# The first two MLP weight pieces issued ahead of x tiles 4 and 5, without a wait

## The diff under test

In SyncE's order, pieces 0 and 1 (`ww`) move in front of x tiles 4 and 5 (`xx`), right behind the second half of the pooling weights (`y`); and the wait for that half's landing ahead of piece 0 is gone. Pieces 2 and 3 have no wait of their own, and piece 4 still waits for the landing of piece 1. The orders of the other engines stay as they were.

```diff
     "sp": {
-        1: ["xyxyxxyxxwwwwywxxxwwwwwsxwwxxxwwwwxxxxxlPOPoOPoOPoO"],
+        1: ["xyxyxxywwxxwwywxxxwwwwwsxwwxxxwwwwxxxxxlPOPoOPoOPoO"],
     },
...
             elif kind == "piece":
                 k = C.before["st", s]
-                if k == 0:
-                    e.wait_ge(in_wpool[1], 16)
                 if k == 4:
                     e.wait_ge(in_first[1], 16)
                 if k >= 10:
```

## The computation

```python
def sqrelu_mlp(h, w_up, w_down):
    a = jax.nn.relu(h @ w_up)
    return (a * a) @ w_down

def pool_mixer(h, hist, pos0, w_pool, pool_scale):
    ...   # d: trailing-window mean minus token, windows 2, 4, 8, 16 by channel group
    out = jnp.einsum('blgc,gcd->blgd', d, w_pool).reshape(bsz, L, D_MODEL)
    return out * pool_scale, u[:, N - POOL_STATE:]

for i in range(DEPTH):
    h = rmsnorm(x, norm_mix[i])
    ...   # dx from pool_mixer (i = 0) or conv_mixer (i = 1)
    x = x + dx
    x = x + sqrelu_mlp(rmsnorm(x, norm_mlp[i]), w_up[i], w_down[i])
```

## Baseline

| what | value |
|---|---|
| time, median of 3 runs | 1289.45 us (1289.13 to 1290.36) |
| time of the profiled execution | 1290.1 us |
| its span, slowest core | 1288.6 us |
| spans of the 8 cores | 1284.7 to 1288.6 us |
| PE busy | 1247.9 us (97%) |
| DVE, ACT, POOL busy | 774.3, 582.4, 499.4 us |
| mean granted TensorE clock | 0.996 to 0.999 |

### Its profile

The page is one execution under the profiler, slowest core; times in us unless marked ns, Lnnn a source line. Parts: engine busy times, 40 slices in busy tenths (PEclk is TensorE's granted clock), DMA queues, the critical chain, the costliest instruction groups (busy, mean ns, idle before and its releaser), DMA issues.

```text
span 1288.6 us, 27574 instructions; the slowest of 8 cores (1284.7 to 1288.6 us)
## 1 busy us (share of the span) xinstructions
PE 1247.9 (97%) x8506; PEld 807.1 (63%) x8648; DVE 774.3 (60%) x1244; ACT 582.4 (45%) x1167; POOL 499.4 (39%) x674
## 2 busy tenths in 40 slices
PE   5999999999999999999999999999999999999996
PEld 3665657666766676654545444666666666666664
DVE  5777534554555445468888777555464555555667
ACT  6785544334333466642222235733333333334665
POOL 4626555433542321145556512445355424520000
PEclk9999999999999999999999999999999999999999
DMA  8852455354351621344434512854643343522122
GB/s 227 266 180 65 131 189 180 123 160 147 124 158 64 196 53 34 65 118 140 152 124 130 183 36 45 172 147 141 214 137 119 104 169 127 157 90 98 75 91 115
DMA packets 101355, 168.95 MB, mean 131 GB/s; under 512 B 43432, under 2 KB 68776, under 8 KB 101216
## 3 DMA queue, kind: packets, MB, share of 16 engines
q1 hardware_dynamic: 101214, 167.18, 42.2%
q10 hardware_dynamic: 2, 0.00, 0.0%
HBM read 122.21 MB, written 35.48 MB: 122 GB/s over the span
## 4 chain that ended last, share of the span: by engine, by line
PE 90%; ACT 4%; issue 2%; DVE 2%; DMA 1%; POOL 0%; SPq 0%; ACTq 0%; DVEq 0%; POOLq 0%
PE ps L1072 33%; PE ps L1094 28%; PE ps L1168 14%; PE ps L1119 4%; PE ps L1107 4%; PE ps L1179 4%; ACT junk L1197 1%; PE ps L1044 1%; DMA wpf<-w_pool 1%; ACT relu L1251 1%; ACT aT L1262 1%; PE ps L1057 1%; PE ps L1023 0%; PE ps L1132 0%; ACT sd L1200 0%
## 5 line engine op out<-in xcount | busy, mean ns | idle before, releaser
L1422 DVE TENSOR_TENSOR X<-ps,X 128x512 f32<-128x512 f32 x441 | 304.4, 691 | 346.1 <-PE ps L1094 345.8
L1072 PE MATMUL ps<-hT,ring 128*128 128x256 bf16 (+1 forms) x4032 | 482.0, 273 | 0.1
L1072 PEld LDWEIGHTS ps<-hT,ring 128*128 128x128 bf16 x4032 | 394.1, 98 | 99.4 <-issue 0.6
L1094 PE MATMUL ps<-ring,aT 128*128 128x512 bf16 x1662 | 408.5, 379 | 10.5 <-DVE X L1422 2.3
L1251 ACT ACTIVATE relu<-ps 128x512 f32<-128x512 f32 (+2 forms) x312 | 174.5, 559 | 432.6 <-PE ps L1072 406.3
L1094 PEld LDWEIGHTS ps<-ring,aT 128*128 128x128 bf16 x1764 | 171.8, 98 | 162.9 <-issue 9.3
L1589 POOL TENSOR_SCALAR ring<-stage,gcolsb 128x256 bf16<-128x256 f32 x320 | 162.3, 528 | 208.0 <-DMA stage<-wst 128.8
L1262 ACT ACTIVATE aT<-relu 128x512 bf16<-128x512 f32 (+2 forms) x312 | 184.7, 592 | 33.9 <-PE ps L1119 4.9
L1168 PE MATMUL ps<-hT,ring 128*128 128x512 bf16 (+2 forms) x944 | 192.3, 357 | 1.0
L1448 DVE TENSOR_TENSOR X<-ps,X 128x512 f32<-128x512 f32 x216 | 137.6, 683 | 43.4 <-PE ps L1119 40.3
L1168 PEld LDWEIGHTS ps<-hT,ring 128*128 128x128 bf16 x960 | 93.7, 98 | 95.3 <-issue 1.4
(11 more groups left out here) (91 smaller groups left out, 852.0 us busy)
## 6 DMA issues: line engine op xcount, KB each, us to landing
stage<-wst SPq DMA_DIRECT2D x152, 512.0 KB, 5.0
wmix<-outb SPq DMA_DIRECT2D x28, 896.0 KB, 4.9
ring<-wmix SPq DMA_DIRECT2D x49, 512.0 KB, 5.4
X<-xin SPq DMA_DIRECT2D x18, 512.0 KB, 9.2
y<-yo SPq DMA_DIRECT2D x16, 512.0 KB, 2.6
X<-wst SPq DMA_DIRECT2D x8, 512.0 KB, 9.8
wpf<-w_pool SPq DMA_DIRECT2D x2, 512.0 KB, 11.1
y<-yo SPq DMA_DIRECT2D x4, 256.0 KB, 2.3
```

The source lines that it names most:

```text
L1072: mm = e.matmul(bank(kb)[:, 256 * x:256 * x + n], w_sup_of(ci, fb // 2)[:, d, (fb % 2) * 128:(fb % 2) * 128 + 128], hT[:, d, c0:c0 + n], s ...
L1094: mm = e.matmul(bank(kb), sup_operand(it, m)[:, k, :], w_mix_of(ci, m)[:, k, :], start=opens_bank(s) and k == 0, stop=k == 3, skip_group_c ...
L1422: e.tensor_tensor(out=x, in0=bank(kb), in1=x, op=ALU.add).then_inc(dve_ps, 1)
```

## Timing with the edit

About level: a run takes 0.27% more time than it did.

| | before | changed |
|---|---|---|
| time, median of 8 runs | 1290.3 us | 1293.75 us |
| ratio | | 1.0027, 95% interval 1.0017 to 1.0037 |
| time of the profiled execution | 1290.1 us | 1293.15 us |
| spans of the 8 cores in it | 1284.7 to 1288.6 us | 1289.2 to 1291.6 us |
| median of those spans | 1286.3 us | 1290.5 us |

The change makes the kernel slower by 0.27%, about 3.5 us. No core of the changed kernel's profiled run is as fast as the slowest core before.

What follows compares the result with a forecast made beforehand. The prediction took TensorE to bound the kernel almost everywhere and summed only the first 40 us, where TensorE waits for data: 1289.45 + 1.5 = 1291.0 us, range 1288.9 to 1293.1 us.

Steps and rivals of the forecast that it cites:

- a loss of over 0.2%: Whole kernel: slower by over 0.2%, chance 0.20, beside 0.75 for within 0.2% and 0.05 for faster by over 0.2%.
- the tiles slip: First 40 us: 1 MB ahead of tiles 4 and 5 costs about 4 us; tile 5's h ends near 28.9, not 25.0.
- passing 1.5 us of the loss on to TensorE: TensorE in the first 40 us: of 1.9 us lost at the normalised tiles, 1.5 us reaches it.
- a loss of 1.9 us: GpSimd's normalised tiles for the MLP: they start near 31.6 us instead of 29.73 us.
- small slacks: Start of TensorE's MLP work: small room against the 1.9 us, as its first transpose waits for the identity, now issued earlier.
- 2.05 us wait of GpSimd for piece 1: GpSimd before converting piece 1 at 28.40 us: the change removes this 2.05 us wait.
- The carrier: GpSimd's order: tile 5's h, two conversions of 1.36 us each, then normalised tiles near 31.6 us, delaying TensorE.
- pieces 4 to 7 give nothing: Later MLP weight pieces: their earlier issue gains nothing, because TensorE doesn't wait for them.

## Looking back

### Why the prediction was wrong

It said slower, 1291.0 us with a range of 1288.9 to 1293.1 us. Measured were 1293.75 us (1293.16 us in the median of the six runs that enter the ratio), slower by 0.27%; a loss of over 0.2% had been given a chance of 0.20. The direction was right, the size was not.

**The main cause of the loss.** One megabyte of weights stands in the queue ahead of x tiles 4 and 5. ScalarE begins tile 4 at 22.3 us instead of 19.15 us (medians of the 8 cores), and TensorE's first MLP matmul comes at 38.4 instead of 35.3 us, 3.1 us later (2.7 us in the mean of the cores). The span of a core, in the mean of all cores and runs, went from 1286.7 to 1289.9 us, 3.2 us, and the time by 3.5 us. With 0, 1, 2 and 4 pieces ahead of the tiles, and the wait gone in each case, the kernel took 1290.56, 1292.5, 1293.75 and 1297.1 us. It is the position and not the earlier issue: with the wait alone removed and the order put back the ratio to the kernel before was 0.9994 (0.9984 to 1.0004).

**That the tiles slip: right, the size a little too large.** The prediction priced 1 MB at 4 us and moved tile 5's h by 3.9 us; it moved by 3.2 us in the median. One piece of 512 KB cost 1.5 us, in runs with none, one, two and four of them ahead. Beside this stands what the Trainium skill says in "DMA: Bandwidth & Descriptors", section "Queues, rings and completion order": each DMA engine consumes the descriptors of a ring in ring order. By that rule what is queued later on a ring can't start ahead of what is queued earlier on it, and the runs with 0, 1, 2 and 4 pieces ahead agree with it.

**The step that failed: passing 1.5 us of the loss on to TensorE.** The prediction set against a loss of 1.9 us some "small slacks" and the end of a 2.05 us wait of GpSimd for piece 1. The delay went on whole: 3.2 us at tile 4, 3.15 us at the first normalised tile for the MLP, 3.1 us at the first MLP matmul. In all seven kernels that were profiled that matmul stands 15.9 to 16.4 us behind ScalarE's start on tile 4 (medians; 15.0 to 18.1 us on single cores, and 16.2 to 16.3 us on seven of the eight cores of the changed kernel). So in the medians next to nothing of the delay was absorbed, though the chain of work that ended last went back to tile 4's load on one core only before (on five to the second half of the pooling weights, on two to tile 2's load). In the changed kernel it goes back to tile 4's load on all eight. The medians say that the paths were about equally long, so that a longer load of tile 4 was enough to hold up every core.

**Why it was mis-sized.** It was worked out on the slowest core, and that core had a wait that was nearly its own. GpSimd took 5.83 us from tile 5's h to the first normalised tile there, 4.74 us on one other core and 3.77 us on the six others, which didn't wait for piece 1. What the change could win at this wait was won on two cores; tile 4 came later on all eight, by 0.5 to 4.4 us. On the core that the prediction was read from, TensorE's first MLP matmul even came earlier, at 36.84 instead of 38.15 us; on the seven others it came 1.4 to 5.1 us later. That core had been late for another reason too: the second half of its pooling weights was usable only at 18.95 us (at 16.1 us on the earliest core) and in the changed run at 16.2 us, and how much of its gain comes from that isn't shown. Before, one core was late while the others stood near 34 to 37 us; with the change all stand at 36.8 to 39.0 us, and the slowest of them sets the time. That this is why the estimate was too small is argued from one profiled execution of each kernel.

**The carrier was named wrongly.** The prediction followed GpSimd: tile 5's h, two conversions, then the normalised tiles. With the conversions moved ahead of tile 4's and 5's h, the first normalised tile came 2.05 us earlier and TensorE's first MLP matmul only 0.3 us, no more than tile 4 itself was earlier in that run. ScalarE carries it: it waits 4.88 us for tile 4 on the slowest core, and behind the statistics (mean squares) of tiles 4 and 5 come, in its order, the cast of another tile's band sums to bf16, which TensorE awaits for 3.24 us, and the statistics of the first tiles for the MLP. On all eight cores the chain of work that ended last runs from tile 4's load over ScalarE, TensorE and VectorE to the first MLP matmul, without GpSimd. The Trainium skill states in "Perfetto Trace Analysis", section "Tensor Engine Instruction (MATMUL, LD_WEIGHTS)", that the execution queues of ScalarE, VectorE and GpSimd are strictly first in, first out; the trace agrees, as that cast ran at 25.98 us, behind the late tile, and at 21.48 us (on core 0) once it was put ahead of it. The cast is not alone in this: with two casts ahead of the statistics TensorE waited 4.47 us for tile 4's h instead, ScalarE came to tile 4 3.5 us later, and the kernel took 1297.61 us. Which of the steps behind the statistics (casts, h, normalised tiles) has how much room of its own was not taken apart further.

**That pieces 4 to 7 give nothing: right.** GpSimd no longer waits for them (before, up to 2.54 us for one on the slowest core and 4.32 us on another), and TensorE wins nothing by it: the mean of the cores is 2.7 us behind the kernel before at the first MLP matmul and 3.1 us at about 800 us.

### What to carry to other kernels

A transfer that is moved ahead in a queue can be paid for by what it overtakes, here with 1.5 us for 512 KB; so look first at which of the overtaken loads an in-order engine already waits for, since here a path that was no longer than its neighbours became the longest on every core. Read the moments around the change on all cores and take the median and the slowest: a wait that only one core has is no gain of the kernel. And an earlier load helps only if something that the limiting engine waits for comes earlier by it: even with GpSimd's conversions put ahead of the tiles that the pieces delayed, the first normalised tile came 2.05 us earlier and TensorE's first MLP matmul 0.3 us.

### What the runs showed of the hardware

In the profiled executions the granted clock fell for a while near 820 us, on some cores and not on others. The windows of all cores, 812 to 830 us, columns: busy time and instructions of PE, PEld, DVE, ACT and POOL, then granted clock, DMA share and GB/s. Core 0 of the kernel before:
```profile
812.00:830.00 18.00, 15.72 (x114) 10.92 (x114) 8.19 (x14) 15.57 (x33) 6.61 (x7) 1.00 1.00 163
```
Core 6 of the changed kernel:
```profile
812.00:830.00 18.00, 15.31 (x101) 10.18 (x99) 7.84 (x13) 14.66 (x33) 7.48 (x8) 0.91 0.90 168
```
Between 813 and 827 us TensorE waits 1.9 to 2.8 us for VectorE on every core of every kernel. In the profiled runs the clock then fell from 2.4 to 1.2 GHz for a while on 2 of 8 cores before and on 7 of 8 in the changed kernel, and the stretch from VectorE's 800th to its 850th instruction took 56.0 to 57.4 us before on cores on which it didn't fall, and 57.6 to 58.4 us in the changed kernel where it did. This is a likely reason why the median span of the profiled executions differs by 4.2 us and the mean over all runs by only 3.2 us. It also misleads whoever compares the two slowest cores: their first MLP matmuls stand at 38.15 and 38.30 us, and 2.0 us of the 3.0 us between their spans arise in this stretch (56.4 against 58.4 us). In the other kernels it fell on 1 core (the wait alone gone), 1 (one piece ahead), 2 (four pieces ahead, though that kernel took 1297.1 us), 1 (conversions first) and 4 (casts first). With the conversions first it fell on one core only, and the mean span over the timed runs was 1290.1 us, as long as the changed kernel's 1289.9 us. So this fall doesn't make the loss, though a share in it can't be ruled out with one profiled run of each kernel.

In the first 42 us the clock fell as well, and it cost nothing on the path where it could be compared: in the changed kernel core 1 had a granted clock of 1.00 from 20 to 42 us and core 7 one of 0.84, and from ScalarE's start on tile 4 to the first MLP matmul they took 16.27 and 16.23 us. TensorE waited for other engines much of that time, which is a likely reason why its clock didn't matter.
